# S5 outputs with the tables as weights, placed by 32-partition copies in place of TensorE transposes

### Which function is being tuned?

```python
y = (jnp.einsum("blgp,ghp->blgh", h_re, C_re.astype(f32))
     - jnp.einsum("blgp,ghp->blgh", h_im, C_im.astype(f32))
     + D.astype(f32) * u)
y = y.reshape(bsz, L, SSM_WIDTH)
zg = jax.nn.gelu(y)
out = zg * jax.nn.sigmoid(zg @ glu_w.astype(f32) + glu_b.astype(f32))
```

### What does the change do?

`outputs` has the two sides of its products exchanged: the tables are the weights (128 columns), `u4` and the states the moving side (64 columns, for the states 63, written one chunk further on). The result has token-in-chunk by channel on partitions and chunks along them. `turn_y` and the evacuation behind it are gone. Instead, after gelu, each block of 32 partitions is copied to its place in `zgT` with scale 0.5: 16 copies of 32 partitions x 128 elements a half, 10 on ACT (`ZA`) and 6 on DVE. The states are stored unshifted, so `rotate_out` works on 512 columns in place of 504, and two memsets on POOL go. `outputs(1)` stands ahead of `w_in_unit(5)` in place of behind it, and the order of work on ACT and DVE in the mixer is changed.

```diff
+ZA = 10
+PA = 5
-        yq = ps[:, 6:8, :].rearrange("p h (k q c) -> p h q k c", k=T, q=4)
-        zgq = zgT.rearrange("p (h e) (c k) -> p h k e c", h=2, k=T)
+        t1q = t1.rearrange("p (i q c) -> p i q c", i=NCH, q=4)
+        zgq = zgT.rearrange("p i (c s) -> p i c s", s=T)
...
-                def gelu_evac(h):
-                    act.wait_ge(zt_ps, l * 2 + (h + 1))
-                    nc.scalar.activation(zgq[:, h], ps[:, 2 + h, :].rearrange("p (k e c) -> p k e c", k=T, e=2),
-                                         ACT.Copy, scale=0.5).then_inc(ze_done, 1)
+                def gelu_place(h):
+                    act.wait_ge(zg_done, l * 2 + (h + 1))
+                    i = slice(2 * h, 2 * h + 2)
+                    for n in range(ZA):
+                        if h == 0 and n == PA:
+                            y_squares(1)
+                        s, q = n // 4, n % 4
+                        nc.scalar.activation(zgq[32 * q:32 * q + 32, i, :, s], t1q[32 * s:32 * s + 32, i, q, :],
+                                             ACT.Copy, scale=0.5).then_inc(zga_done, 1)
...
                 def gelu_H(h):
-                    act.wait_ge(ze_done, l * 2 + (h + 1))
+                    act.wait_ge(zga_done, l * (2 * ZA) + ZA * (h + 1))
+                    act.wait_ge(zgd_done, l * (2 * (16 - ZA)) + (16 - ZA) * (h + 1))
...
                 split_at(l, U_IN + 6)
                 y_squares(0)
+                gelu_tanh(0)
                 c_evac(1)
                 split_at(l, U_IN + 7)
-                gelu_tanh(0)
-                y_squares(1)
+                gelu_place(0)
                 gelu_tanh(1)
-                split_at(l, U_GLU)
+                gelu_H(0)
+                gelu_place(1)
                 conv_first(2)
                 conv_first(3)
-                gelu_evac(0)
-                gelu_H(0)
-                gelu_evac(1)
+                split_at(l, U_GLU)
                 split_at(l, U_WOUT_A0)
                 gelu_H(1)
...
             def rotate_out(l, h):
 
+                co, si, _ = tables(h)
                 cs = slice(8 * h, 8 * h + 8)
-                co, si = cosT[:, cs, 0:NCK - 1], sinT[:, cs, 0:NCK - 1]
-                sr, si_ = Sr[:, cs, 1:NCK], Si[:, cs, 1:NCK]
-                vr, vi, va, vb = (a.rearrange("p (b c) -> p b c", b=8)[:, :, 0:NCK - 1] for a in (zr, zi, za, zb))
+                sr, si_ = (a[:, cs, :].rearrange("p b c -> p (b c)") for a in (Sr, Si))
...
                     nc.vector.scalar_tensor_tensor(at, th[:, 512 * h:512 * h + 512], 1.0,
                                                    ps[:, 6 + h, :], ALU.add, ALU.mult).then_inc(zg_done, 1)
+                    dve.wait_ge(zg_done, l * 2 + (h + 1))
+                    i = slice(2 * h, 2 * h + 2)
+                    for n in range(ZA, 16):
+                        s, q = n // 4, n % 4
+                        nc.vector.tensor_scalar(zgq[32 * q:32 * q + 32, i, :, s], t1q[32 * s:32 * s + 32, i, q, :],
+                                                0.5, None, ALU.mult).then_inc(zgd_done, 1)
...
                 cubic(0)
                 split_at(l, U_IN + 6)
                 gelu(0)
+                split_at(l, U_IN + 7)
+                cubic(1)
                 conv(l, 0)
                 conv(l, 1)
-                split_at(l, U_IN + 7)
-                cubic(1)
+                gelu(1)
+                gelu_L(0)
                 v_evac(l, 1)
-                gelu(1)
                 conv(l, 2)
                 conv(l, 3)
                 b_evac(l, 0)
                 split_at(l, U_GLU)
-                gelu_L(0)
                 split_at(l, U_WOUT_A0)
...
-                    pe.wait_ge(s0_done, l * 2 + 2)
                     pe.wait_ge(s_done, l * 4 + 2 * (h + 1))
-                    for q in range(4):
-                        for n in range(3):
-                            for e in range(2):
-                                b = 4 * (2 * h + e) + q
-                                states, table = ((u4[:, b, :], taps[:, b, :].rearrange("p (k c) -> p k c", k=T)),
-                                                 (Sr[:, b, :], Gr[:, b, 1:T + 1, :]),
-                                                 (Si[:, b, :], Gi[:, b, 1:T + 1, :]))[n]
-                                last = mul(yq[64 * e:64 * e + 64, h, q], states, table,
-                                           start=n == 0, stop=n == 2)
+                    for b in range(8 * h, 8 * h + 8):
+                        c = NCK * (b % 8)
+                        gr = Gr[:, b, 1:T + 1, :].rearrange("p k c -> p (k c)")
+                        gi = Gi[:, b, 1:T + 1, :].rearrange("p k c -> p (k c)")
+                        mul(ps[:, 6 + h, c:c + NCK], taps[:, b, :], u4[:, b, :], start=True, stop=False)
+                        mul(ps[:, 6 + h, c + 1:c + NCK], gr, Sr[:, b, 0:NCK - 1], start=False, stop=False)
+                        last = mul(ps[:, 6 + h, c + 1:c + NCK], gi, Si[:, b, 0:NCK - 1], start=False, stop=True)
                     last.then_inc(y_ps, 1)
-
-                def turn_y(h):
-
-                    pe.wait_ge(zg_done, l * 2 + (h + 1))
-                    for k in range(T):
-                        last = nc.tensor.transpose(ps[:, 2 + h, P * k:P * k + P], t1[:, 512 * h + P * k:512 * h + P * k + P], ident[:])
-                    last.then_inc(zt_ps, 1)
...
                 w_in_unit(l, 4)
-                w_in_unit(l, 5)
                 outputs(1)
-                w_in_unit(l, 6)
-                turn_y(0)
-                turn_y(1)
-                w_in_unit(l, 7)
+                for j in range(5, 8):
+                    w_in_unit(l, j)
```

More of the change, by code:

```diff
@@ L219, in trunk @@
         ysq_done, cub_done, tanh_done, zg_done = sem("ysq_done"), sem("cub_done"), sem("tanh_done"), sem("zg_done")
-        zt_ps, ze_done, zgh_done, zgl_done, s0_done = (
-            sem("zt_ps"), sem("ze_done"), sem("zgh_done"), sem("zgl_done"), sem("s0_done"))
+        zga_done, zgd_done, zgh_done, zgl_done = sem("zga_done"), sem("zgd_done"), sem("zgh_done"), sem("zgl_done")
         glu_h0, th2_done, yy_done = sem("glu_h0"), sem("th2_done"), sem("yy_done")
@@ L960, in rotate_out @@
             def rotate_out(l, h):
+                co, si, _ = tables(h)
                 cs = slice(8 * h, 8 * h + 8)
-                co, si = cosT[:, cs, 0:NCK - 1], sinT[:, cs, 0:NCK - 1]
-                sr, si_ = Sr[:, cs, 1:NCK], Si[:, cs, 1:NCK]
-                vr, vi, va, vb = (a.rearrange("p (b c) -> p b c", b=8)[:, :, 0:NCK - 1] for a in (zr, zi, za, zb))
+                sr, si_ = (a[:, cs, :].rearrange("p b c -> p (b c)") for a in (Sr, Si))
                 dve.wait_ge(scan_done, l * 4 + (2 * h + 2))
-                for o, a, b in ((sr, vr, co), (va, vi, si), (si_, vi, co), (vb, vr, si)):
+                for o, a, b in ((sr, zr, co), (za, zi, si), (si_, zi, co), (zb, zr, si)):
                     nc.vector.tensor_tensor(o, a, b, ALU.mult).then_inc(rot_out, 1)
                 dve.wait_ge(rot_out, l * 8 + (4 * h + 2))
-                nc.vector.tensor_tensor(sr, sr, va, ALU.subtract).then_inc(s_done, 1)
+                nc.vector.tensor_tensor(sr, sr, za, ALU.subtract).then_inc(s_done, 1)
                 dve.wait_ge(rot_out, l * 8 + (4 * h + 4))
-                nc.vector.tensor_tensor(si_, si_, vb, ALU.add).then_inc(s_done, 1)
+                nc.vector.tensor_tensor(si_, si_, zb, ALU.add).then_inc(s_done, 1)
             def rest_y(l, k, gain):
@@ L1367, in mixer @@
                 pool.wait_ge(kc_full, l + 1)
-                pool.wait_ge(et_ps, l * 8 + 8)
-                for state in (Sr, Si):
-                    g.memset(state[:, :, 0:1], 0.0).then_inc(s0_done, 1)
                 for k in range(2):
```

### Where does the old version spend its time?

How to read it: one execution, slowest core, us unless ns; L and a number is a source line. 1 busy time by engine, 2 the same in 40 slices (tenths; PEclk the granted TensorE clock), 3 DMA queues, 4 the chain that set the end, 5 groups by cost and what they waited for, 6 DMA issues and landing times.

```text
span 1041.5 us, 15090 instructions
## 1 busy us (share of the span) xinstructions
PE 1025.4 (98%) x5361; PEld 874.2 (84%) x5361; DVE 652.0 (63%) x752; ACT 510.4 (49%) x700; POOL 365.1 (35%) x577
## 2 busy tenths in 40 slices
PE   7999999999999999999999999999999999999996
PEld 6888888899978888888878888889999888888885
DVE  5545666579876456665767555455888755455465
ACT  5544444564745434434564444444747444434454
POOL 6888999600127889950009500001002000000001
PEclk9999999999999999999999999997999999999999
DMA  9755555423447755554646556552334565555531
GB/s 278 245 184 183 193 171 199 162 82 109 168 156 189 263 172 198 176 194 155 202 140 222 187 179 201 181 181 81 115 130 163 164 209 192 195 171 198 194 143 47
DMA packets 143418, 181.55 MB, mean 174 GB/s; under 512 B 18385, under 2 KB 125585, under 8 KB 143377
## 3 DMA queue, kind: packets, MB, share of 16 engines
q1 hardware_dynamic: 143088, 180.48, 52.5%
q10 hardware_dynamic: 288, 0.52, 0.1%
HBM read 179.93 MB, written 1.05 MB: 174 GB/s over the span
## 4 chain that ended last, share of the span: by engine, by line
PE 97%; DVE 1%; ACT 1%; DMA 1%; issue 0%; POOL 0%; SPq 0%; POOLq 0%; ACTq 0%; DVEq 0%
PE ps L1418 30%; PE ps L1420 29%; PE ps L1419 29%; PE ps L1541 2%; PE ps L1435 1%; PE ps L1690 1%; PE ps L1557 1%; PE ps L1556 1%; PE ps L1652 1%; PE ps L1674 1%; PE ps L1673 1%; DMA raw<-in_ffn_w_up_dram 1%; DVE wL L780 0%; ACT wH L418 0%; DVE uL L807 0%
## 5 line engine op out<-in xcount | busy, mean ns | idle before, releaser
L780 DVE TENSOR_TENSOR wL<-raw,wH 128x1024 fp32r<-128x1024 f32 x336 | 424.5, 1305 | 131.7 <-ACT wH L418 131.7
L418 ACT ACTIVATE wH<-raw 128x1024 fp32r<-128x1024 f32 x336 | 336.2, 1051 | 129.4 <-PE ps L1420 121.8
L1418 PE MATMUL ps<-wH,uH 128*128 128x512 f32 x832 | 329.8, 396 | 4.0 <-DVE wL L780 2.8
L1420 PE MATMUL ps<-wH,uL 128*128 128x512 f32 x832 | 324.5, 390 | 0.0
L1419 PE MATMUL ps<-wL,uH 128*128 128x512 f32 x832 | 324.1, 390 | 0.0
L1418 PEld LDWEIGHTS ps<-wH,uH 128*128 128x128 f32 x832 | 156.3, 188 | 37.0 <-DVE uL L807 2.9
L1420 PEld LDWEIGHTS ps<-wH,uL 128*128 128x128 f32 x832 | 156.1, 188 | 33.5
L1419 PEld LDWEIGHTS ps<-wL,uH 128*128 128x128 f32 x832 | 156.4, 188 | 30.4
L1418 PE MATMUL ps<-wH,hTH 128*128 128x512 f32 x352 | 137.7, 391 | 0.0
L1420 PE MATMUL ps<-wH,hTL 128*128 128x512 f32 x352 | 137.4, 390 | 0.0
L1419 PE MATMUL ps<-wL,hTH 128*128 128x512 f32 x352 | 137.0, 389 | 0.0
(11 more groups left out here) (179 smaller groups left out, 1127.8 us busy)
## 6 DMA issues: line engine op xcount, KB each, us to landing
raw<-in_ffn_w_down_dram SPq DMA_DIRECT2D x88, 512.0 KB, 3.9
raw<-in_ffn_w_gate_dram SPq DMA_DIRECT2D x86, 512.0 KB, 4.0
raw<-in_ffn_w_up_dram SPq DMA_DIRECT2D x86, 512.0 KB, 5.0
raw<-in_w_in_dram SPq DMA_DIRECT2D x32, 512.0 KB, 4.4
raw<-in_w_out_dram SPq DMA_DIRECT2D x16, 512.0 KB, 3.8
raw<-in_ple_w_gate_dram SPq DMA_DIRECT2D x16, 512.0 KB, 3.7
raw<-in_glu_w_dram SPq DMA_DIRECT2D x4, 512.0 KB, 3.7
raw<-in_ple_w_proj_dram SPq DMA_DIRECT2D x4, 512.0 KB, 3.6
```

Of the source, the lines that this page charges most:

```text
L418: nc.scalar.activation(wH[:, slot, w], raw[:, slot, w], ACT.Copy).then_inc(wh_done, 1)
L780: nc.vector.tensor_tensor(wL[:, slot, w], raw[:, slot, w], wH[:, slot, w].bitcast(F32), ALU.subtract).then_inc((wl_half, wl_done)[a], 1)
L1418: mul(o, sH, vH, start=start, stop=False)
L1420: return mul(o, sL, vH, start=False, stop=stop)
```

### How fast was the old version?

| | |
|---|---|
| median of 3 runs | 1043.37 us (1042.46 to 1045.42) |
| the profiled execution | 1043.37 us, its span 1041.5 us, granted clock 0.99 |
| PE busy | 1025.4 us, 98% |
| PEld (weight loads, beside PE) | 874.2 us, 84% |
| DVE busy | 652.0 us, 63% |
| ACT busy | 510.4 us, 49% |
| POOL busy | 365.1 us, 35% |
| chain that ended last | PE 97%, DVE 1%, ACT 1%, DMA 1% |

### What did the forecast say?

The prediction took TensorE to bound the stage, busy all 10.00 us of a window at full clock. Products +10.9 us and transposes -1.6 us gave +9.3 us; 1043.4 + 9.3 = 1052.6 us, range 1049.5 to 1056.

### Did it help?

Change in run time: +0.67%.

| | before | changed |
|---|---|---|
| median of 20 runs | 1041.18 us (1035.06 to 1045.42) | 1048.68 us (1042.33 to 1050.14) |
| ratio | | 1.0067, 95% interval 1.0051 to 1.0083 |
| the profiled execution, span | 1043.37, 1041.5 us | 1048.33, 1046.5 us |
| its granted clock | 0.990 | 0.991 |
| PE busy | 1025.4 us | 1032.0 us |

The changed kernel is slower by 0.67%, 7.0 us, with 5.3 to 8.6 us as the interval; the two medians differ by 7.5 us. The runs of both kernels spread over 8 to 10 us, and the spread goes with the mean granted clock of the run. Compared at one clock the difference is sharp: at 0.991 seven runs of the kernel before took 1040.7 to 1041.1 us and thirteen of the changed one 1048.1 to 1048.7 us, which is 7.5 us. (Runs taken beside the experiments are counted here too.)

The account below looks back on a forecast made before the run.

Parts of the forecast that it names:

- the base: Whole kernel before the change: 1043.4 us, to which the predicted +9.3 us was added.
- Main cause: Output products on TensorE: 128 weight columns slow the instructions, +10.9 us over the four halves of two layers.
- The removed transposes: Eight transposes a layer leave TensorE, 0.8 us a layer, 1.6 us saved in all.
- The mis-sized term: Output products, each half: 48 x (0.111 - 0.054) = 2.7 us more, 10.9 us over four halves.
- The reason behind the pace: Output products: paces read from the profile, 0.054 us an instruction before, 0.11 us after as in the drive products.
- The strongest rival: Output products keep 0.054 us, only transposes' 1.6 us saved: 1041.8 us; chances 0.03 faster, 0.04 within 0.3%.
- No new wait: TensorE, with copies moved to ACT and DVE: no new wait or under 1 us; a GLU wait could add 2 to 4.

### Why the direction was right and the size too large

The forecast was slower by 9.3 us, at 1052.6 us with 1049.5 as the lower bound. The kernel became slower by 7.0 us (5.3 to 8.6), 7.5 us at one clock, at 1048.68 us, below the range. Of the 3.9 us between forecast and measurement, 2.2 us are the base that the sum was added to, 1.2 us are the size of the change, and 0.5 us stay open. Counted from its own base the lower bound stood at +6.1 us, so the base is what put the time outside the range.

**Main cause, right.** The output products, with tables of 128 columns as weights, take 5.39 us a half where states of 64 columns took 2.98 us. That is 2.41 us on an engine that waits for nothing there, 9.6 us over two layers. With these products as the only change to the kernel before, one run took 9.4 us more than runs of before at the same clock. The removed transposes give back 2 x 0.79 us. From the first state-input product of the mixer to the statistics matmuls behind it, the traces show 3.9 us more in each layer.

**The mis-sized term.** For the cost of the products the prediction took 48 instructions times the difference of two paces, 48 x (0.111 - 0.054) = 2.7 us a half; it is 2.41 us. The paces are right, and the ends of the group were left out. From the last projection matmul to the first narrow product TensorE took 0.21 us, the first four narrow instructions took 0.27 us where each later four take 0.22, and from the start of the last four to the next projection matmul it took 0.32 us. With the wide products, which start in pairs every 0.22 us, these are 0.12, 0.16 and 0.20 us. So the narrow form pays 0.32 us a half more at its ends, which the change saves: over four halves 10.9 - 9.6 = 1.3 us of the 9.3. The Trainium skill, in "TensorEngine Tiling (Array Packing)", section Key Properties, says that changing the tiling mode drains the TensorE. The traces agree with a cost at both ends: up to the first narrow product 0.09 us more, and 0.12 us more on the way out. The narrow half read from the projection matmul ahead to the one behind, 2.98 us, against 48 x 0.111 = 5.3 us for the wide one would have given 4 x 2.35 - 1.6, about 8 us.

**The base, too high.** The sum was added to 1043.37 us, the median of three runs. Over 20 runs the kernel before took 1041.18 us, 2.2 us less. With 8.1 us (4 x 2.41 - 2 x 0.79) on this base, the time is 1049.3 us, 0.6 us from the measured one. The runs of one kernel spread with the granted clock: the changed kernel took 1042.3 us at 0.998, 1048.5 us at 0.991 and, in one further run, 1053 us at 0.987. The traces show where: in the stretch of small tap products and transposes behind long projection work, just ahead of the state-input products. In layer 1 the profiled run of the kernel before had a clock of 0.89 of full speed from 200 to 210 us and that of the changed kernel had 1.00; in layer 2, from 710 to 730 us, both had 0.63 to 0.68. With only the products changed, a run at a mean of 0.996 had 0.86 in layer 1 and 1.00 in layer 2. Full speed is the level of 2.4 GHz, and a mean below 1 means part of the window at 1.2 GHz. Whether a run keeps its clock there is luck for a comparison of few runs.

**The reason behind the pace, not seen.** The prediction read 0.054 us an instruction for narrow weights and gave no reason for it; its pace for the new form held, but the mechanism behind both was not seen. The 0.054 us come from two matmuls at a time, one on each half of the output's partitions: with one side's products left out, instructions started 0.109 us apart and the half took the same 2.98 us. With both sides and only half of the moving columns the pace went to 0.029 us. So in the narrow form the moving columns set the time, divided by two sides; in the wide form 64, 63 or (in the tap products before the stage) 32 moving columns all start 0.11 us apart, so the short moving side saves nothing, and I read the width of the weights as what sets it. The same page of the Trainium skill states, in Key Properties, that different tiles can load and multiply in parallel, and under When to Use Tiling that a moving side of 64 columns or fewer calls for swapping the operands and tiling by columns. Both agree with the traces: the kernel before was that swap, and the change undid it. Putting each wide table back as two narrow ones on two sides brought a half from 5.39 to 3.16 us.

**The strongest rival, fallen.** The prediction's way to a time that is not slower was that only the first load of a wide table shows, the new products keep 0.054 us an instruction, and the kernel takes 1041.8 us. The wide product instructions start 0.11 us apart all through the group, so the cost is paid on each of them and not on the first alone.

**No new wait: right, and for the reason given.** The prediction said that the later start of projection and GLU leaves the copies their time, and TensorE waited for no placed copy. How much hangs on this was not foreseen: with the old, fast products in the otherwise changed kernel TensorE waited 2.2 us a layer for DVE, and the kernel was 3.5 us slower than before at the same clock, although its transposes were gone. So products alone +9.4 us and the rest alone +3.5 us make 7.5 us together: the slow products cover the delays of DVE. One of these waits, 0.5 us a layer, comes from the new place of the second half's products, and ended ahead of any placement copy. For the rest it stays open whether the copies or the new order of work causes them.

**Still open.** The halves and transposes add up to 8.1 us, from the stage in the traces the two layers lose 7.8 us, and at one clock the runs lose 7.5 us. Runs at one clock differ by 0.4 to 0.6 us among themselves, and the rest of this was not followed up.

### What carries over to other kernels?

Before exchanging weights and moving side of small products, read which of the two sets the pace: here an instruction with 128 weight columns took 0.11 us whether 32, 63 or 64 columns moved, and 64 weight columns on two sides of the output ran two at a time. Size a group from the last matmul ahead of it to the first behind it, not from its inner pace, and take the base from as many runs as the comparison will have, at a known clock. And judge a saving on other engines with the final length of the TensorE stage: work that hides under slow matmuls turns into waits as soon as they are made fast.

### What was not expected of the hardware?

With the program order changed so that the products of one output side stood before those of the other, the other side's matmul still started (at 243.99 us) 0.01 us behind the second kind of product of the first side and ahead of its third (244.20 us), and the group took 3.25 us, not the 5.4 us estimated for one side after the other. The Trainium skill, in "TensorE: Matmul & The Clock Gate", section The mechanism, says of matmuls packed into the array that they start and end strictly in program order. The starts in the records here are out of it, and the measurement decides for the starts; the ends are modelled in these records and show nothing on this. I read it as two sides that advance each at its own pace. How far ahead a side may run was not tried.
